# Beginning of a fourteen-stage block kernel: vector c first, other vectors by another queue, x normed between additions, modulation sums folded on VectorE

## The diff under test

The rows of c and c_2 are loaded first, on SyncE's queue, then the modulation units; x goes over ScalarE's queue, and positions and the other vectors over GpSimd's. The 16 rows of c are turned by themselves, and the additions begin after them. The copy of the other columns, the norming of x for the first stage, the angles of the rotation and the decay series stand between additions, and the first `turn_x` ahead of the first `mod_sum`. In every group two reductions of VectorE with a transpose of 32 x 32 blocks (`mod_fold`) cut `mod_acc` to 128 x 96, and `mod_sum` is four matmuls with 24 columns each. In ffn1 stages `mod_sum` and `mod_finish` of the first group come one job later. `stripes`, four identities of 32 one above the other, is made at the beginning and no longer in the conv stage.

```diff
+        stripes = sb("stripes", [P, 32])
+        mod_t = sb("mod_t", [P, MODC // 32])
...
-        vec = [("mod_b", 2 * 72), ("norm_g", 48), ("c", 8),
+        vec = [("c", 8), ("c_2", 8), ("mod_b", 2 * 72), ("norm_g", 48),
                ("lru_conv_w", 40), ("lru_conv_b", 10), ("lru_b_r", 10), ("lru_b_i", 10), ("lru_lambda", 10),
-               ("c_2", 8), ("ada_b_2", 4 * 48), ("norm_g_2", 4 * 4 * 8), ("mla_q_norm_g_2", 6),
+               ("ada_b_2", 4 * 48), ("norm_g_2", 4 * 4 * 8), ("mla_q_norm_g_2", 6),
                ("mla_kv_norm_g_2", 4), ("conv_b_pw1_2", 16), ("conv_w_dw_2", 8 * WIDTH), ("conv_b_dw_2", 8),
                ("conv_ln_g_2", 8), ("conv_ln_b_2", 8)]
         ROW, NROW = param_rows(vec)
...
-            sp.dma_start(pos_i[:, :], t["positions_2"]).then_inc(pos_landed, 16)
-            sp.dma_start(x[:, :, :], t["x"][0].rearrange("(b p) d -> p b d", p=P)).then_inc(x_landed, 16)
-            for name, count in vec:
-                src, r = vectors[name], 0
-                while r < count:
-                    a = ROW[name] + r
-                    n = min(count - r, P - a % P)
-                    sp.dma_start(rows[a % P:a % P + n, a // P, :], src[r:r + n, :]).then_inc(loaded, 16)
-                    r += n
+            for name, count in vec[:2]:
+                sp.dma_start(rows[ROW[name]:ROW[name] + count, 0, :], vectors[name][:, :]).then_inc(c_loaded, 16)
...
+            pool.dma_start(pos_i[:, :], t["positions_2"]).then_inc(pos_landed, 16)
+            for name, count in vec[2:]:
+                src, r = vectors[name], 0
+                while r < count:
+                    a = ROW[name] + r
+                    n = min(count - r, P - a % P)
+                    pool.dma_start(rows[a % P:a % P + n, a // P, :], src[r:r + n, :]).then_inc(loaded, 16)
+                    r += n
...
+            act.dma_start(x[:, :, :], t["x"][0].rearrange("(b p) d -> p b d", p=P)).then_inc(x_landed, 16)
             act.wait_ge(consts, 1)
             act.wait_ge(turn_read, 1)
             act.activation(cact[:, 0:KD], col("c", 0, KD), ACT.Silu)
-            act.activation(cact[:, KD:2 * KD], col("c_2", 0, KD), ACT.Silu)
+            act.activation(cact[:, KD:2 * KD], col("c_2", 0, KD), ACT.Silu).then_inc(cact_ready, 1)
+            act.wait_ge(x_landed, 16)
+            act.preload_act_table_set("natural_log_exp_and_others")
+            for b in range(2):
+                square(xt[:, b, :], x[:, b, :], b)
+                tokens_inverse(b, 22 + b)
+            act.wait_ge(turn_read, 2)
             act.activation(lsp[:, 0, :], col("lru_lambda", 0, NB), ACT.Abs).then_inc(cact_ready, 1)
-            act.wait_ge(cact_ready, 1)
+            act.wait_ge(cact_ready, 2)
             act.activation(lsp[:, 1, :], lsp[:, 0, :], ACT.Exp, scale=-1.0).then_inc(cact_ready, 1)
-            pieces(0, 2)
+            act.wait_ge(rope_arg, 1)
+            act.activation(rope[NOPE:P, :], rs[NOPE:P, 0, :], ACT.Sin).then_inc(rope_ready, 1)
+            pieces(0, 4)
 
             for st in stages:
                 p, c, w, g = 2 * st["c"], st["c"], st["w"], st["n"]
-                if after(g) == "first":
-                    act.wait_ge(x_landed, 16)
-                    for b in range(2):
-                        square(xt[:, b, :], x[:, b, :], b)
-                        tokens_inverse(b, 22 + b)
-                    pieces(p + 2, p + 4)
-                    act.wait_ge(rope_arg, 1)
-                    act.activation(rope[NOPE:P, :], rs[NOPE:P, 0, :], ACT.Sin).then_inc(rope_ready, 1)
-                elif after(g) == "final":
+                if after(g) == "final":
...
-            def mod_sum(g, w, a=0, b=MODC // P):
-
-                if a == 0:
-                    is_free(pe, w)
-                    pe.wait_ge(mod_used, 2 + UNITS * (g + 1))
-                for j in range(a, b):
-                    ins = pe.matmul(mod_out(w)[:, j:j + 1], mod_acc[:, P * j:P * j + P], one1[:, 0:1],
-                                    start=True, stop=True)
-                if b == MODC // P:
-                    ins.then_inc(turn_done, 1)
-                    k.add("turn", 1)
+            def mod_sum(g, w):
+
+                is_free(pe, w)
+                pe.wait_ge(mod_folded, 2 * (g + 1))
+                for i in range(4):
+                    ins = pe.matmul(mod_out(w)[32 * i:32 * i + 32, :], stripes[:, :],
+                                    mod_t[:, :].rearrange("p (j i) -> p j i", i=4)[:, :, i], start=True, stop=True)
+                ins.then_inc(turn_done, 1)
+                k.add("turn", 1)
...
+            pe.wait_ge(stripes_made, 1)
+            pe.wait_ge(c_loaded, 32)
+            turn(0, [rows[0:2 * KD, 0, :]])
+            turned()
             pe.wait_ge(loaded, 16 * NLOADS)
-            turn(0, [rows[0:min(P, NROW - P * j), j, :] for j in range(NPT)])
+            turn(0, [rows[0:min(P, NROW - P * j), j, :] for j in range(1, NPT)])
             turned()
 
             pe.wait_ge(pos_ready, 1)
@@ -1439,6 +1448,7 @@
             for j in range(2):
                 pe.matmul(bk[:, 0, j:j + 1], rrow[:, j, :], one1[0:1, 0:1], start=True, stop=True)
             pe.matmul(bk[:, 2, 0:S], one1[0:1, :], pos_f[:, :], start=True, stop=True).then_inc(rope_in, 1)
+            turn_x(0)
             mod_sum(0, 0)
             turned()
             pe.wait_ge(rope_read, 1)
@@ -1452,7 +1462,8 @@
                 elif g:
                     is_free(pe, w)
                     keep_busy(job_banks(w)[:, 3, :], 16 if after(g) == "post" else 6)
-                turn_x(w)
+                if g:
+                    turn_x(w)
...
-                        gate_up(c + 2 * b, w + b, 0, second=(lambda: mod_sum(st["groups"][0], w + 9)) if b == 8 else None)
+                        gate_up(c + 2 * b, w + b, 0, second=(lambda: mod_sum(st["groups"][0], w + 10)) if b == 9 else None)
...
+            def mod_fold(g, h):
+
+                dve.wait_ge(mod_used, 2 + UNITS * g + UNITS - 1 + h)
+                dve.tensor_reduce(mod_t[:, h * MODW // 32:(h + 1) * MODW // 32].unsqueeze(2),
+                                  mod_acc[:, h * MODW:(h + 1) * MODW].rearrange("p (b c) -> p b c", c=32),
+                                  AX_X, ALU.add, apply_transpose=True).then_inc(mod_folded, 1)
...
-                tokens_normed(g)
+                if g:
+                    tokens_normed(g)
...
+            turn_in(cols[:, 0:2 * KD], 0, 2 * KD)
+            dve.wait_ge(cact_ready, 1)
...
+                if r == 3:
+                    dve.wait_ge(pos_landed, 16)
+                    dve.tensor_copy(pos_f[:, :], pos_i[:, :]).then_inc(pos_ready, 1)
+                    turn_in(cols[:, P:NROW], 0, NROW - P)
+                if r == 4:
+                    tokens_normed(0)
+                if r == 5:
+                    angles()
+                    angles_folded()
+                if r == 6:
+                    decay_series()
+                    decay_ends()
+            for h in range(2):
+                mod_fold(0, h)
             mod_finish(0, 0)
-            pieces(0, 2)
+            pieces(0, 4)
...
+                        if b == 8:
+                            mod_fold(st["groups"][0], 0)
                         pieces(p + 4 * b + 4, p + 4 * b + 6)
                         if b == 8:
-                            mod_finish(st["groups"][0], w + 9)
+                            mod_fold(st["groups"][0], 1)
                         else:
                             mod_add(st["groups"][1], b - 9, 1)
                         pieces(p + 4 * b + 6, p + 4 * b + 8)
+                        if b == 9:
+                            mod_finish(st["groups"][0], w + 10)
...
                                 mod_add(st["groups"][1], v // 2, v % 2)
+                                if v >= 14:
+                                    mod_fold(st["groups"][1], v - 14)
```

More of the change, by code:

```diff
@@ L55, in param_rows @@
         n += count
+        if name == "c_2":
+            n = -(-n // P) * P
     return at, n
@@ L145, in build @@
             assert vectors[name].shape[0] == count, (name, vectors[name].shape, count)
-        NLOADS = sum((ROW[n] + m - 1) // P - ROW[n] // P + 1 for n, m in vec)
+        NLOADS = sum((ROW[n] + m - 1) // P - ROW[n] // P + 1 for n, m in vec[2:])
         NPT = -(-NROW // P)
@@ L203, in build @@
         v = place([("cu", [P, KD, UP], F32), ("cacc", [P, KD, S], F32), ("stack", [P, KD, 4, XS], F32),
[L204 to L207, removed]
+                   ("quads", [P, 2, FOURS, 4, Q], F32), ("wrows", [P, 2, P], F32), ("wcols", [P, FOURS * Q], F32)])
+        cu, cacc, stack, quads, wrows, wcols = (
+            v[n] for n in ("cu", "cacc", "stack", "quads", "wrows", "wcols"))
         v = place([("conv_y", [P, 2, D], F32), ("above_y", [P, KD * UP - 2 * D], F32), ("conv_bias", [P, D], F32)])
@@ L250, in build @@
         mod_used = sem("mod_used")
+        mod_folded = sem("mod_folded")
         turn_done = sem("turn_done")
@@ L366, in build @@
```

(61 more changed lines are left out.)

## The computation

```python
def second_block(x, c, positions, ada_w, ada_b, norm_g, ...):
    c_act = jax.nn.silu(c)
    for i in range(DEPTH_2):
        ...
        mod = c_act @ ada_w[i] + ada_b[i]
        sh_m, sc_m, gt_m, sh_f, sc_f, gt_f = jnp.split(mod, 6, axis=-1)
        h = _rmsnorm(x, norm_g[i, 0]) * (1.0 + sc_m[:, None]) + sh_m[:, None]
        ...
        x = x + gt_m[:, None] * _rmsnorm(y, norm_g[i, 1])
        h = _rmsnorm(x, norm_g[i, 2]) * (1.0 + sc_f[:, None]) + sh_f[:, None]
        y = _sq_relu_mlp(h, ffn_w1[i], ffn_w2[i])
        x = x + gt_f[:, None] * _rmsnorm(y, norm_g[i, 3])
    return x
```

## The kernel as it stood

| what | us |
|---|---|
| time, median of 3 runs (lowest, highest) | 2366.29 (2363.32, 2375.26) |
| span of the profiled execution | 2365.1 |
| TensorE busy | 2204.4 (93%) |
| VectorE busy | 1598.9 (68%) |
| ScalarE busy | 1199.6 (51%) |
| GpSimd busy | 343.1 (15%) |
| matmuls of `mod_sum`, 672 in 14 groups | 96.0 |
| chain that ended last, share of TensorE, of VectorE | 82%, 8% |
| last load of the rows issued, landed | 11.22, 12.70 |
| copy of the turned rows to `cols`, VectorE | 1.10 |
| norming x in the first stage, VectorE, 5 instructions | 1.79 |
| one addition (`mod_add`) of 128 x 1536, mean | 1.81 |

### One profiled run, no edit

How to read it: one execution, slowest core, us unless ns; L and a number is a source line. 1 busy time by engine, 2 the same in 40 slices (tenths; PEclk the granted TensorE clock), 3 DMA queues, 4 the chain that set the end, 5 groups by cost and what they waited for, 6 DMA issues and landing times.

```text
span 2365.1 us, 37968 instructions
## 1 busy us (share of the span) xinstructions
PE 2204.4 (93%) x14752; PEld 2008.6 (85%) x14752; DVE 1598.9 (68%) x1832; ACT 1199.6 (51%) x1840; POOL 343.1 (15%) x525
## 2 busy tenths in 40 slices
PE   2999999999999996999988999989998899998998
PEld 2998887998899795899876998868987898877987
DVE  6767765667776776776787676536776776664654
ACT  2544455544553465653565554526544554575543
POOL 0111100111121103021101120330211221000210
PEclk9999999999999997999999999899998899998999
DMA  8788883788887872798766678643788378442653
GB/s 336 251 301 293 280 302 121 239 294 310 262 311 256 308 221 77 227 320 282 256 217 208 194 269 275 185 119 124 252 289 241 91 257 286 145 136 72 186 197 107
DMA packets 298883, 537.79 MB, mean 227 GB/s; under 512 B 11249, under 2 KB 188924, under 8 KB 298748
## 3 DMA queue, kind: packets, MB, share of 16 engines
q1 hardware_dynamic: 263452, 358.05, 46.7%
q0 software_dynamic: 35296, 177.87, 21.4%
HBM read 530.12 MB, written 1.11 MB: 225 GB/s over the span
## 4 chain that ended last, share of the span: by engine, by line
PE 82%; DVE 8%; ACT 5%; issue 3%; DMA 2%; SPq 0%; POOL 0%; DVEq 0%; ACTq 0%
PE bk L1368 12%; PE bk L1369 12%; PE bk L1370 12%; PE bk L1267 9%; PE bk L1269 9%; PE bk L1268 9%; PE bk L1422 4%; DVE w_lo L1750 2%; PE bk L1312 1%; PE bk L1255 1%; PE bk L1257 1%; PE bk L1256 1%; DVE mod_acc L1769 1%; PE bk L1625 1%; DMA mod_raw<-in_ada_w 1%
## 5 line engine op out<-in xcount | busy, mean ns | idle before, releaser
L1750 DVE TENSOR_TENSOR w_lo<-raw,w_hi 128x1024 fp32r<-128x1024 f32 (+5 forms) x720 | 833.8, 1186 | 511.9 <-ACT w_hi L830 510.1
L830 ACT ACTIVATE w_hi<-raw 128x1024 fp32r<-128x1024 f32 (+5 forms) x720 | 683.5, 976 | 680.6 <-PE bk L1269 338.0
L1368 PE MATMUL bk<-a_hi,w_hi 128*128 128x256 f32 x2332 | 666.6, 286 | 9.9 <-DVE a_lo L1835 5.0
L1369 PE MATMUL bk<-a_lo,w_hi 128*128 128x256 f32 x2332 | 664.8, 285 | 0.0
L1370 PE MATMUL bk<-a_hi,w_lo 128*128 128x256 f32 x2332 | 664.6, 285 | 0.0
L1368 PEld LDWEIGHTS bk<-a_hi,w_hi 128*128 128x128 f32 x2332 | 452.1, 194 | 11.4 <-DVE wcols L2111 5.0
L1369 PEld LDWEIGHTS bk<-a_lo,w_hi 128*128 128x128 f32 x2332 | 452.0, 194 | 0.0
L1370 PEld LDWEIGHTS bk<-a_hi,w_lo 128*128 128x128 f32 x2332 | 451.6, 194 | 0.0
L1769 DVE SCALAR_TENSOR_TENSOR mod_acc<-mod_raw,cact,mod_acc 128x1536 f32<-128x1536 f32 x182 | 329.8, 1812 | 37.5 <-DMA mod_raw<-in_ada_w 22.6
L1269 PE MATMUL bk<-w_hi,hid_lo 128*128 128x512 f32 x832 | 327.5, 394 | 0.0
L1267 PE MATMUL bk<-w_hi,hid_hi 128*128 128x512 f32 x832 | 324.8, 390 | 2.9 <-DVE w_lo L1750 2.9
(11 more groups left out here) (346 smaller groups left out, 3035.3 us busy)
## 6 DMA issues: line engine op xcount, KB each, us to landing
raw<-in_ffn_w SPq DMA_DIRECT2D x128, 1024.0 KB, 5.7
mod_raw<-in_ada_w POOLq DMA_DIRECT2D x128, 768.0 KB, 6.2
raw<-in_ffn_w_gu SPq DMA_DIRECT2D x88, 1024.0 KB, 7.7
mod_raw<-in_mod_w POOLq DMA_DIRECT2D x80, 768.0 KB, 6.8
raw<-in_ffn_w_down SPq DMA_DIRECT2D x40, 1024.0 KB, 7.2
first_mod<-in_mod_w SPq DMA_DIRECT2D x16, 768.0 KB, 10.0
raw<-in_sb_w_qkv SPq DMA_DIRECT2D x12, 1024.0 KB, 7.1
raw<-in_conv_w_pw SPq DMA_DIRECT2D x12, 1024.0 KB, 5.8
```

What stands on the lines that cost most here:

```text
L830: ins = act.activation(o(w_hi[:, p % OPS, :]), r(raw[:, c % RAWS, :]), ACT.Copy)
L1368: pe.matmul(o, wh, a_hi[:, f, :], start=(f == 0), stop=False)
L1369: pe.matmul(o, wh, a_lo[:, f, :], start=False, stop=False)
L1750: ins = dve.tensor_tensor(o(w_lo[:, p % OPS, :]), r(raw[:, c % RAWS, :]), o(w_hi[:, p % OPS, :].bitcast(F32)), ALU.subtract)
```

## A guess before measuring

TensorE was taken to bound the kernel nearly everywhere, except the beginning, where VectorE's additions come first. The terms gave 2366 - 6 - 22 = 2338 us; the prediction was 2337 us, 8 in 10 between 2318 and 2353.

## On the chip

New time over old: 0.9889, so faster.

The changed kernel takes 2342.39 us (median of 4 runs, 2338.06 to 2345.90), the kernel before in the same series 2367.53 us (4 runs, 2363.32 to 2375.26). The ratio is 0.9889, with a 95% interval of 0.9869 to 0.9909: 25.1 us less, faster by 1.1%.

What follows compares the result with a forecast made beforehand.

Steps and rivals of the forecast that it cites:

- Middle sums: Four sums inside ffn1 stages, between matmuls of busy TensorE: four short matmuls replace 48, 5.5 us each, 22 us gained.
- Beginning: Start of the kernel: VectorE's modulation additions begin 13 us earlier, mod_finish 3 us earlier, norming and turning gone; gain 6 us.
- Stage ends: Nine further sums where TensorE would wait for normed x anyway; a fold delays x; 0 us, give or take 5.
- The way to a slower end: Stage ends: 28 folds of 7 us hold VectorE back, idle TensorE restarts at lower clock; about 2400 us; slower 0.05.

## Looking back

### Why the prediction was right in its total and wrong in two of its steps

The main cause of the measured gain is the replacement of four sums, those inside the ffn1 stages between matmuls of a busy TensorE. With these four alone put back, at their old place and without their folds, the kernel took 2366.5 us, against 2342.4 us for the changed kernel and 2369.7 us for the kernel before beside it: 24.1 us of the 25 to 27 us between the two kernels. The forecast was 2337 us with 2318 to 2353 (its terms add up to 2338); it came 2342.4 us. That the total came so near is in part luck: costs that the forecast left out nearly cancelled.

- **Middle sums, forecast 22 us, measured 24 us.** That the four sums between products are nearly the whole gain was right. What was missing is in the price of one. Forecast was the length of 48 matmuls, 6.5 us, less a little. Two things were left out that nearly cancel. First, the clock: in or right behind the matmuls of one column the granted clock falls to half, while TensorE is busy all the time, and stays there for 3.4 to 5.2 us of real products behind them. With the four sums put back, they last 29.1 us together in the trace (8.0, 8.2, 7.7 and 5.3), and 17.6 us of products behind them run at half the clock, 8.8 us lost: 38 us. Second, a new wait: `mod_finish` stood behind weight pieces on VectorE, and TensorE waited 2.5 us for it in each stage; behind three of the four waits the clock was down for another 3.4 us. That is 10 + 5 us, and the short sums take 0.3 us each: 16 us, so 22 us of difference by the traces, 24 by the medians. In the trace of the kernel before the four sums were cheaper, 25.2 us and 9.5 us of clock behind them, 35 us; less 16 that is 19 us. Moving `mod_finish` ahead of two weight pieces removed wait and clock and took the kernel to 2329.1 us, a further 13.3 us. From there to the kernel with the four old sums it is 37.4 us; 38 less 1.2 for the short sums is 37.
- **Beginning, forecast 6 us, measured 3.** This step was mis-sized, in the start of the additions and in the waits. The forecast was that the additions begin at 6 us, that waits for loads cost 3 to 5 us, that `mod_finish` comes 3 us earlier than before, and that norming and turning x ahead of it gives 5 us more, less 1 or 2 for a lower clock. The lengths of the pieces were right: from the first addition to `mod_finish` VectorE's work is 42.7 us, forecast 27 + 12.2 + 3.4 = 42.6. But the additions begin at 8.53 us, when the first unit has landed (silu(c) is there at 7.6 us, and not near 6), and between the first addition and `mod_finish` VectorE stands still for 7.9 us: 4.0 us for the next unit, 3.3 us for the other vectors, 0.5 us for the short sum. So `mod_finish` came at 59.15 us, 2.5 us later than before. The way from `mod_finish` to the first product became 4.7 us shorter (4.1 us for 8.8), as forecast, and all of the gain lies there. With the old beginning alone put back the kernel took 2345.5 us.
- **Why the beginning gave so little** for additions that start 10.7 us earlier: before, 9.3 us of angle and decay work on VectorE ran beneath the 10.4 us sum on TensorE. With the sum gone there is nothing to run beneath, and the work counts in full. The forecast had priced that, and two runs bear it out: with the decay series moved out of the beginning `mod_finish` comes 4.6 us earlier, and with the norming of x moved into the wait for the other vectors 3.5 us earlier. In the time of the whole kernel neither could be told from the spread.
- **Stage ends, forecast 0 give or take 5, measured 0 to 3.** Right in size, but not by the argument given. With the nine old sums at the heads put back the kernel took 2342.1 us. The sums did stand where TensorE would wait for the normed x: that wait is 60.2 us in the changed kernel and 15.2 us with the nine old sums. But the step that a fold ahead of the closing additions would delay x by its own length was wrong: at the first head the closing additions begin at 259.54 us with the folds and at 259.31 us without, because the fold fell into a wait of 3.5 us for the next modulation unit. There 2.0 us were won; over all nine nothing shows.
- **The way to a slower end** had folds of 7 us; they take 1.78 us. A TensorE that restarts at a lower clock behind its waits, part of it, is real, but the old sums at the heads lower the clock as well: TensorE works 114.6 us at half its clock with them and 111.3 us in the changed kernel.

By the page "TensorE: Matmul & The Clock Gate" of the Trainium skill (Part 1: The HAM clock gate) the array's clock has two levels, 1.2 GHz as the idle state and 2.4 GHz that activity releases. The trace agrees with the two levels: wherever it is recorded the granted clock is 0.5 or 1.0, and products come every 0.21 or 0.12 us. But the engine wasn't idle here: in or right behind 48 matmuls of one column, back to back, the clock fell at each of the four places in the middle.

### What to carry to other kernels

Ask of work taken from the bounding engine where it stood: between its own products it was worth its full length and more, at a place where the engine would wait for another engine's result it was worth next to nothing, and four of fourteen sums brought nearly everything here. When an exchange between two engines becomes short on one side, look at the order on the other: a consumer's tiny instruction behind a large one that waits for something else makes a new wait, and moving that instruction (`mod_finish`) ahead of two weight pieces won 13.3 us here, half of what the whole change had won. Work that is hidden beneath a sum gets a price once the sum is gone. And before a difference of a few us is given to an edit, compare a stage that the edit doesn't touch: with its work unchanged the ninth stage took 136.1 us in the changed kernel and 131.1 us with `mod_finish` moved, because TensorE worked 18.8 us of it at half its clock in the one and 8.4 us in the other.

### What was not expected of the hardware

- TensorE that is busy for 20 of 20 us was granted 0.74 of its clock. In the kernel before it fell in or right behind every sum of 48 one-column matmuls inside a stage, in stretches of 3.4, 6.8 and 10.2 us. Four matmuls of 24 columns did not bring it down: in the kernel with `mod_finish` moved it stays at 1.00 around all four.
- Behind a wait of 2.5 us the clock was down for 3.4 us in three of four cases in the changed kernel, in all four with the nine old sums at the heads, and in none of four with the old beginning, though the waits are the same. So the price of one such wait can't be told ahead from its length.
- A row load costs GpSimd's queue about 0.52 us to issue, against 0.25 to 0.5 us on SyncE's queue before. GpSimd issued its first load at 8.98 us, 4.5 us after its last preparing instruction, in which the trace shows nothing.
- A reduction of VectorE with a transpose of 128 x 1536 to 128 x 48 takes 1.78 us, as long as an addition with a factor of the same 1536 columns (1.81 us).
